# Centring the values once, in place of centring the outputs, in a recurrence with decay

## The edit

The turn of the values multiplies with identity minus 1/64 within a head, in place of the identity, so that the values arrive in token order already centred over the head's channels. The state, the chunk products and the outputs are then those of centred values. The mean product and the subtraction are gone, the output copy writes straight to the tile that the square reads, and in the first three passes VectorE squares where it centred before, ahead of the second mask and merge. The constants are 64 columns wider.

```diff
+                     ("low_strict", P), ("sc64", P), ("id64", CR), ("centre64", CR),
...
+    put("centre64", (i % CR == h) - 1.0 / CR)
...
                 def turn(n, k):
...
-                        ins = heads(turn_bank(n, k), i * CR, ch(src)[:, i, :] if k == 0 else src[:, i, :], self.con("id64"))
+                        ins = heads(turn_bank(n, k), i * CR, ch(src)[:, i, :] if k == 0 else src[:, i, :], self.con("id64" if k else "centre64"))
...
-                def mean(n):
-                    at(pe, n, "o", 1)
-                    pe.matmul(bank[3][:], self.con("ones64"), o, start=True, stop=True).then_inc(S["m1"], 1)
-
...
-                    mean(n)
                     if more:
                         scores(n + 1, 1)
                         turn(n + 1, 0)
...
                 def out_copy(n):
                     at(dve, n, "ot", 1)
-                    dve.tensor_copy(o, bank[3][:]).then_inc(S["o"], 1)
-
-                def centre(n):
-                    at(dve, n, "m1", 1)
-                    dve.scalar_tensor_tensor(oc, bank[3][:], -1.0 / CR, o, ALU.mult, ALU.add).then_inc(S["oc"], 1)
+                    dve.tensor_copy(oc, bank[3][:]).then_inc(S["oc"], 1)
...
                         bonus_out(n + 1)
                         masked(n + 1, 0, 0)
                         first_merge(n + 1, 0)
-                        centre(n)
+                        centre_square(n)
                         masked(n + 1, 0, 1)
                         first_merge(n + 1, 1)
-                        centre_square(n)
                         masked(n + 1, 1, 0)
                         masked(n + 1, 1, 1)
                     else:
-                        centre(n)
                         centre_square(n)
                     finish(n)
```

More of the change, by code:

```diff
@@ L66 @@
 for _name, _cols in (("ident", P), ("ones", P), ("ones64", P), ("upper", P), ("below", P), ("low", P),
-                     ("low_strict", P), ("sc64", P), ("id64", CR),
+                     ("low_strict", P), ("sc64", P), ("id64", CR), ("centre64", CR),
                      ("lev64_up", 6 * CR), ("lev64_low", 6 * CR), ("iota128", P), ("iota_blk", NBLK), ("iota_tok", NT),
@@ L983, in rwkv_stage @@
                  bb=1, rk=1, bs=1, bon=1, pr=6, sc=4, am=4, tr=3, tok=3, init=1, upd=12, turn=2, tur=10, y=10, ye=10, wt=8, w=10,
-                 m0=1, c1=8, rh=8, c2=8, u=8, c3=8, st=8, ot=1, o=1, m1=1, oc=1, osq=1, m2=1, vl=1, vr=1, yy=2, mx=1)
+                 m0=1, c1=8, rh=8, c2=8, u=8, c3=8, st=8, ot=1, oc=1, osq=1, m2=1, vl=1, vr=1, yy=2, mx=1)
         with ExitStack() as c:
@@ L1014, in rwkv_stage @@
             gs, bon = g(2, H), g(2, H)
-            o, oc, osq, var = (g(H) for _ in range(4))
+            oc, osq, var = (g(H) for _ in range(3))
             ki, ni, kh, nh, vt, kht, nht, tur, ye, us = (g(NCH, CR) for _ in range(10))
```

## What the kernel has to compute

```python
def rwkv7_scan(r, w, k, v, kk, b):
    def step(state, inp):
        r_t, w_t, k_t, v_t, kk_t, b_t = inp
        sa = jnp.einsum('bhvk,bhk->bhv', state, kk_t)
        state = (state * w_t[:, :, None, :] - sa[..., None] * b_t[:, :, None, :]
                 + v_t[..., None] * k_t[:, :, None, :])
        return state, jnp.einsum('bhvk,bhk->bhv', state, r_t)
...
    o = rwkv7_scan(r_h, w_h, k_h, v_h, kk, kk * a_h)
    mean = jnp.mean(o, axis=-1, keepdims=True)
    var = jnp.mean(jnp.square(o - mean), axis=-1, keepdims=True)
    o = ((o - mean) * lax.rsqrt(var + RWKV_GN_EPS)).reshape(bsz, T, D_A) * lnx_w + lnx_b
    bonus = jnp.sum(r_h * k_h * r_k, axis=-1, keepdims=True) * v_h
    return (o + bonus.reshape(bsz, T, D_A)) * g
```

## Where the time went without the edit

| what | value |
|---|---|
| time, median of 3 runs | 1346.96 us (1344.13 to 1347.5) |
| time of the profiled execution | 1343.8 us |
| its span | 1341.9 us |
| mean granted TensorE clock | 0.975 of full speed |
| TensorE busy | 1235.0 us (92%) |
| VectorE busy | 550.0 us (41%) |
| ScalarE busy | 377.2 us (28%) |
| DMA rate in the first fortieth of the span | 222 GB/s |

### Its profile

The page is one execution under the profiler, slowest core; times in us unless marked ns, Lnnn a source line. Parts: engine busy times, 40 slices in busy tenths (PEclk is TensorE's granted clock), DMA queues, the critical chain, the costliest instruction groups (busy, mean ns, idle before and its releaser), DMA issues. The chain is left out here.

```text
span 1341.9 us, 22648 instructions
## 1 busy us (share of the span) xinstructions
PE 1235.0 (92%) x9275; PEld 728.3 (54%) x9275; DVE 550.0 (41%) x1092; ACT 377.2 (28%) x687; POOL 109.7 (8%) x164
## 2 busy tenths in 40 slices
PE   6999999898999999999999999998999999999930
PEld 4444756565777476575855755554554554444510
DVE  3227654444310385656856535442111111111118
ACT  4274424242222351624416221111111111111113
POOL 0000000000000010100101000002222222222100
PEclk9999999999999999999999999998999999999975
DMA  5200100003000201101105033007999988899427
GB/s 222 69 0 3 33 18 2 2 2 111 3 1 1 79 19 31 32 18 32 34 2 199 22 126 146 32 17 238 336 325 329 325 314 315 309 322 316 185 108 301
DMA packets 114163, 167.05 MB, mean 124 GB/s; under 512 B 11286, under 2 KB 96796, under 8 KB 108956
## 3 DMA queue, kind: packets, MB, share of 16 engines
q1 hardware_dynamic: 104860, 148.98, 31.9%
q0 software_dynamic: 9216, 16.80, 3.4%
HBM read 157.34 MB, written 25.18 MB: 136 GB/s over the span
## 5 line engine op out<-in xcount | busy, mean ns | idle before, releaser
L750 PE MATMUL bank<-hT_or_x,w_three 128*128 128x512 f32 x384 | 177.9, 599 | 4.1 <-ACT gdn_raw L653 2.1
L2083 PE MATMUL bank<-w_gate_up_early,lru_w_or_z 128*128 128x512 f32 x256 | 112.6, 593 | 0.7 <-ACT lru_w_or_z L2153 0.7
L2083 PE MATMUL bank<-mixT,lru_w_or_z 128*128 128x512 f32 x256 | 112.5, 592 | 0.0
L750 PEld LDWEIGHTS bank<-hT_or_x,w_three 128*128 128x128 f32 x384 | 68.9, 192 | 70.0 <-issue 66.3
L2153 ACT ACTIVATE lru_w_or_z<-bank 128x512 f32<-128x512 f32 x32 | 19.1, 597 | 270.5 <-PE bank L2075 270.5
L2228 DVE COPY ex_hid_t<-bank 128x256 f32<-128x256 f32 x32 | 13.6, 425 | 187.1 <-PE bank L2088 187.1
L1097 PE MATMUL bank<-hT_or_x,w_three 128*128 128x512 f32 x192 | 89.9, 607 | 0.0
L2083 PEld LDWEIGHTS bank<-mixT,lru_w_or_z 128*128 128x128 f32 x256 | 48.7, 190 | 61.1 <-issue 61.1
L2083 PEld LDWEIGHTS bank<-w_gate_up_early,lru_w_or_z 128*128 128x128 f32 x256 | 48.5, 190 | 61.2 <-issue 61.2
L603 POOL TENSOR_TENSOR gdn_work<-gdn_work,cons_sb 128x512 f32<-128x512 f32 x8 | 12.8, 1620 | 642.1 <-ACT gdn_work L675 642.1
L1092 PE MATMUL bank<-arena 64*64 64x64 f32 x1280 | 57.6, 221 | 5.6 <-ACT arena L1401 4.9
(11 more groups left out here) (397 smaller groups left out, 1913.2 us busy)
## 6 DMA issues: line engine op xcount, KB each, us to landing
w_gate_up_early<-moe_w_gate SPq DMA_DIRECT2D x16, 1024.0 KB, 5.7
w_gate_up_early<-moe_w_up SPq DMA_DIRECT2D x16, 1024.0 KB, 10.2
w_down_early<-moe_w_down SPq DMA_DIRECT2D x16, 1024.0 KB, 12.1
mixT<-moe_w_gate SPq DMA_DIRECT2D x16, 1024.0 KB, 5.7
mixT<-moe_w_up SPq DMA_DIRECT2D x16, 1024.0 KB, 10.3
ex_w_down<-moe_w_down SPq DMA_DIRECT2D x16, 1024.0 KB, 12.1
w_three<-w_in SPq DMA_DIRECT2D x18, 512.0 KB, 3.8
fin_y<-expert_rows SPq DMA_DIRECT2D x8, 1024.0 KB, 13.2
```

Source lines behind the costliest of these rows:

```text
L750: ins = pe.matmul(self.bank[b0 + half][:], wqkv[:, m, kt, :], self.hT[:, kt, half * HALF:(half + 1) * HALF], start=kt == 0, stop=kt == KT - 1)
L2083: ins = pe.matmul(bank[gb][:], xt[:, b, kt, :], W[w][0][:, kt, :], start=kt == 0, stop=kt == KT - 1)
```

## Measured

New time over old: 0.9956, so close to no change.

| | before | changed |
|---|---|---|
| time, median of ten runs each | 1344.64 us | 1339.45 us |
| lowest to highest | 1343.5 to 1347.54 us | 1336.29 to 1342.68 us |
| span of the profiled execution | 1341.9 us | 1337.2 us |
| mean granted TensorE clock in it | 0.975 | 0.975 |

The ratio is 0.9956, with a 95% interval of 0.9943 to 0.9969: the kernel is faster, by about 5.9 us (4.2 to 7.7); the two medians alone differ by 5.2 us. In a later series of seventeen executions of the kernel before, one took 1876.1 us at a granted clock of 0.651; the median of that series, 1345.34 us, counts it, and every ratio and mean clock leaves it out. The predicted 1342.8 us and its range (from 1340.3) lie above the measured median.

The account below looks back on a forecast made before the run. TensorE was taken as the limit at pass ends: 3 x 1.05 + 0.85 = 4.0 us, up to 0.3 more, against about 0.15 for constants. Forecast 1342.8 us, 4.2 less, range 1340.3 to 1345.4.

Parts of the forecast that it names:

- The mechanism: At pass ends TensorE never idles; VectorE's square ends by 193.89, before the variance product; expert-weight transfers don't swallow the gain.
- The centring turn costs nothing: In the turn of the values, the centred turn has the same shape and number of products, so nothing was charged.
- the wider constants: At the constant load, 32 KiB more was charged about 0.15 us, at 222 GB/s.
- The price of one product: At pass ends, a removed mean product saves 1.05 us in each of three passes, 0.85 in the last.
- the score group that comes before: Ahead of the mean product in three passes, 1.90 against 1.80 us start to start: up to 0.3 us more gain.
- The starting point: For the whole kernel, the 4.2 us gain was taken from 1346.96 us, giving 1342.8 us.
- The clock: Over 1235 us of busy TensorE, clock 0.975 to 0.97 costs some 6 us, about 1349 us; slower had chance 0.05.

## Afterwards

### Why the prediction was wrong in the size and right in the mechanism

**The cause of the gain.** The main cause is TensorE's time in the four removed mean products. TensorE runs without idle time at the end of every pass. Past the four pass ends the same products come 4.43 us earlier than in the kernel before, a lead of 0.50 us from the start apart, and 4.2 us of that are left at the end of the execution. With one product per pass put back, whose result nothing reads, the time returned to 1344.59 us, a ratio of 0.9993 (0.9985 to 1.0002) to the kernel before. With VectorE's copy, centring operation and order put back, and TensorE left as changed, the kernel kept 1339.18 us, 0.9946 (0.9927 to 0.9966). With four unread products at each pass end, twelve more than in the kernel before, it was slower, 1354.04 us, 1.0070 (1.0054 to 1.0087).

**The mechanism: right.** The prediction said that TensorE runs without idle time there, that VectorE's square, moved to where it centred before, would end ahead of the variance product, and that the gain would not be swallowed by the expert weights' transfers. In the changed kernel the square ends at 192.55 us, the variance product starts at 194.23 with no idle time before it, and the weights' queue still waits 225.5 us for TensorE.

**The centring turn costs nothing: right.** The turn with identity minus 1/64 took 1.10 us, as with the identity, and with the turn and the wider constants alone the time was 1345.09 us, 0.9995 (0.9986 to 1.0004). The prediction also charged 0.15 us for the wider constants. That can't be seen: among the six profiles with the wider constants alone the first product starts anywhere from 4.50 to 5.06 us.

**The price of one product: a little low.** The prediction took 1.05 us for each of the first three passes, from one start to the next, and allowed 0.3 us over the three for the score group that comes before. Measured by the same products in both traces it is 1.19, 1.19 and 1.20 us, and 0.85 in the last pass: 4.43 us where the prediction's sum was 4.0 and its forecast 4.2. The rest is the score groups beside the product: the one ahead of it takes 1.90 us in place of about 1.77 (3.54 us for two), the one behind it 1.80. The prediction saw the first of these and allowed 0.1 us for each pass end, where some 0.15 us came.

**The starting point: this step failed, and it is the largest part of the miss.** The 4.2 us of gain were taken from 1346.96 us, the median of three runs, which were 1344.13, 1346.96 and 1347.5 us. The median of ten was 1344.64 us, and of the later series 1345.71 and 1345.34 us. Of the 3.35 us between the forecast 1342.8 and the measured 1339.45 us, 2.32 are the starting point: the same gain taken from 1344.64 us gives 1340.5, 1.0 us above the measured time. The price of the product, above, and the clock, below, bear on that remainder. The profiled execution, which the rows came from, had already taken only 1343.8 us.

**The clock: put at nothing in the sum, and named only as a loss.** The prediction knew the clock only as a way to a slower kernel: a fall of the mean granted clock from 0.975 to 0.97, at some 6 us. The runs lean the other way. The kernels without the mean product (the changed one in two series, and the one with VectorE's part put back) have 22 executions with a listed clock, with a mean of 0.9739; the kernel before has 39 in the two later series, with a mean of 0.9723. At 0.975 or more lie 11 of the 22, and 4 of the 39. Among executions of the same kernel, 0.001 more of mean clock goes with 0.89 us less (a straight line through all of them, each kernel with its own level). So 0.0016 is worth an estimated 1.4 us in the mean, and the prediction's fall of 0.005 would cost 4.4 us and not 6. The 1.4 us come on top of TensorE's 4.4 us and would make up most of why the timed gain is larger: the ratios of the changed kernel were 0.9956 (0.9943 to 0.9969) and, in a second series, 0.9944 (0.9923 to 0.9964), where 4.4 us alone would give 0.9967. The first interval still holds that value, the second doesn't. This share of the clock is worked out from the spread of executions; no run changed the clock alone.

**What stays open.** Why the kernels without the product keep the higher clock more often wasn't found. The work behind the recurrence is the same and only arrives some 4.4 us sooner; no run changed the arrival alone. At the same clock the straight line puts them about 5.2 us below the kernel before, 0.8 us more than the traces show at the pass ends and 1.0 us more than they show at the end; no run settles that remainder.

### What to carry to other kernels

An operation that is linear in an input can often be folded into a constant product that the input passes anyway; the gain is the removed engine time only where that engine is the limit, so look first whether the rows around it show idle time. Price a removed product by the whole stretch between two fixed neighbours and not by the distance to the next start, since its neighbours change too. When the expected gain is near a third of a per cent, three runs are no starting point: their spread here (3.4 us) was nearly the gain itself.

### What the runs showed of the hardware

A whole-array product (128 x 128) between products on 64 x 64 parts cost more here than the same product among its like. It cost 0.86 us between gate products, which use the whole array, or as a further one in a row, and 1.20 us alone between score groups, which use 64 x 64 parts. Moved beside the bonus product, which uses the whole array, it gave back 0.32, 0.30 and 0.30 us at the three pass ends. The Trainium skill, in TensorEngine Tiling (Array Packing), section Key Properties, states that changing the tiling mode drains TensorE; the trace agrees as to an extra cost, about 0.34 us for going there and back, though its rows show the time and not the drain itself.

The same idle time of 2.45 us in the router left the granted clock at 1.00 in an execution of the changed kernel and was followed by stretches at 0.61 and 0.53 in one of the kernel with one product put back, which took 2.96 us longer there over the same work. Ten executions of the changed kernel itself had mean granted clocks from 0.970 to 0.977. The Trainium skill, in TensorE: Matmul & The Clock Gate, section What's actually happening, states that the activity monitor runs free of the kernel's start, so that the same kernel varies from run to run; the trace agrees as to the variation, but the higher mean of the kernels without the product isn't explained by it.
